# Splits, squares and loads moved ahead of the stages that use them, in a two-layer encoder trunk on eight cores

### Which function is being tuned?

```python
def trunk(x, c, ada_w, ada_b, norm_g, ...):
    cs = silu(c)
    for i in range(2):
        shift, scale, gate = split(cs @ ada_w[i] + ada_b[i], 3)
        h = rms_norm(x, norm_g[i]) * (1 + scale) + shift
        out = even_layer(h, ...) if i == 0 else odd_layer(h, ...)
        x = x + gate * out
    return rms_norm(x, final_g)

def even_layer(h, ...):      # one projection, two local attentions, gate, ev_w_out
    u = h @ ev_w_in
    return concat(neighbourhood(u), window_gqa(u)) * silu(gate_of(u)) @ ev_w_out

def odd_layer(h, ...):       # one projection, latent attention over all keys, gate, mla_w_out
    q_lat, kv_lat, k_rope, gate = split(h @ mla_w_in)
    q, kv = rms_norm(q_lat) @ w_qb, rms_norm(kv_lat) @ w_kvb
    return attention(q, kv, rope(k_rope)) * silu(gate) @ mla_w_out
```

### What was edited?

At the start, the weights of the modulation are loaded ahead of the tokens, and the first two halves are worked on ahead of the token norm. For the second half of the tokens VectorE adds the squares in two operations, and TensorE sums them in two products in place of eight, one slot later. The output weights of layer 0 are loaded in the local stage, and so are the first tokens' activations; the last store is no longer waited for at the end of that stage. The latent key weights are loaded and split, and the latent weights' squares are taken, in the output stage. The first two gate products move from the own stage to the end of the latent stage. The final output weights are split during the last two heads of the latent attention. In the final stage the last head's normalisation runs beside the first products, VectorE takes the lower parts from GpSimd, and the last row tile is handled in two halves. In the local stage two masks share the place of two others.

```diff
...
+            for half in range(2):
+                ada(half)
             for q in range(4):
                 quadrant(0, q)
             for n in range(EARLY):
                 sp.dma_start(bias[:, n], mod.bias_of(n)).then_inc(small_in, 16)
-            for half in range(4):
+            for half in range(2, 6):
                 ada(half)
             weights(0)
-            for half in range(4, 2 * EARLY):
+            for half in range(6, 2 * EARLY):
                 ada(half)
             weights(1)
...
             def sum_squares(i):
-                if i == 3:
-                    pe.wait_ge(rooted, 2)
                 for k in range(KT):
+                    if i == 1 and k == 4:
+                        spread_rstd(0)
                     pe.wait_ge(x_squared, 8 * i + k + 1)
                     nc.tensor.matmul(half_ps(i)[0:1], mod.all_ones[:, 0:1], square_at(i // 2, 2 * (i % 2) + k // 4, k % 4),
                                      start=(k == 0), stop=(k == KT - 1)).then_inc(x_summed, 1)
+
+            def sum_added(i):
+                if i == 3:
+                    pe.wait_ge(rooted, 2)
+                pe.wait_ge(x_added, 2 * (i - 1))
+                for k in range(2):
+                    nc.tensor.matmul(half_ps(i)[0:1], mod.all_ones[:, 0:1], square_at(1, 0, k), start=(k == 0), stop=(k == 1)).then_inc(x_summed, 1)
...
-                    if (g, slot) == (0, 4):
-                        sum_squares(2)
                     if (g, slot) == (0, 5):
+                        sum_added(2)
+                    if (g, slot) == (0, 6):
                         turn_roots(2)
                     if (g, slot) == (1, 0):
                         spread_rstd(2)
-                        sum_squares(3)
                     if (g, slot) == (1, 1):
+                        sum_added(3)
+                    if (g, slot) == (1, 2):
                         turn_roots(3)
-                    if (g, slot) == (1, 2):
+                    if (g, slot) == (1, 3):
                         spread_rstd(3)
...
+            def add_squares(i):
+                both = [xv[:, 1, v] for v in (A11, S1)]
+                dve.wait_ge(x_squared, 8 * (i + 1))
+                nc.vector.tensor_tensor(both[0], both[0], both[1], ALU.add).then_inc(x_added, 1)
+                dve.wait_ge(x_added, 2 * (i - 2) + 1)
+                nc.vector.tensor_tensor(both[0][:, 0:2 * CH], both[0][:, 0:2 * CH], both[0][:, 2 * CH:4 * CH], ALU.add).then_inc(x_added, 1)
...
+            weigh_half(0, 0)
+            weigh_half(0, 1)
             invert_roots(0)
-            weigh_half(0, 0)
+            dve.wait_ge(small_in, 16 * EARLY)
+            add_bias(0)
             normalise_x(0)
...
                         normalise_x(2)
-                        invert_roots(3)
-                        normalise_x(3)
+                        add_squares(3)
...
+                    if (g, slot) == (1, 2):
+                        invert_roots(3)
+                    if (g, slot) == (1, 3):
+                        normalise_x(3)
...
                         part_w(1, 0)
+                        add_squares(2)
...
-        mask_window, mask_second = sb("mask_window", [P, 2, 3 * P]), sb("mask_second", [P, 2, 3 * P])
+        mask_window, mask_second = [x[:].rearrange("p i o c -> p (i o c)")[:, 0:2 * 3 * P].rearrange("p (h c) -> p h c", h=2)
+                                    for x in (mask_edge, mask_inner)]
...
                 if pair == 4:
+                    sp.wait_ge(table_done, TABLES[3])
...
                 for lo, hi in zip(cuts, cuts[1:]):
+                    if pair == PAIRS - 1 and lo:
+                        for pp in range(PB):
+                            sp.wait_ge(stored[pp], so_far(STORES, PAIRS - PB + pp))
+                        sp.dma_start(m.mix_ahead[:].rearrange("p (k c) -> p k c", c=P), m.mixT[:, :, 0:P].rearrange("k p c -> p k c"))\
+                          .then_inc(m.mix_ahead_in, 16)
                     sp.wait_ge(mixed_done, mixed_to[groups_[hi - 1]])
+                    last_cut = pair == PAIRS - 1 and hi == NB
                     sp.dma_start(m.mixT[pair, :, lo * BAND:hi * BAND], mixed[pair % PB][:, lo * BAND:hi * BAND])\
-                      .then_inc(stored[pair % PB], 16)
+                      .then_inc(m.last_stored if last_cut else stored[pair % PB], 16)
                 if pair + PB < PAIRS:
                     load(pair + PB)
-            for pp in range(PB):
-                sp.wait_ge(stored[pp], so_far(STORES, PAIRS - PB + pp))
+                if pair + PB == PAIRS - 1:
+                    sp.dma_start(m.w_ahead[:], a["ev_w_out"]).then_inc(m.w_ahead_in, 16)
...
+            kind, at = ITEMS[i]
+            return m.w_ahead[:, at] if kind == "w" else raw[at % RAW] if at else m.mix_ahead[:]
...
+                if (kind, at) == ("mix", 0):
+                    act.wait_ge(m.mix_ahead_in, 16)
+                elif kind == "mix":
+                    act.wait_ge(raw_in[at % RAW], 16 * (at // RAW + (at % RAW > 0)))
+                elif at == 0:
+                    act.wait_ge(m.w_ahead_in, 16)
+                elif at == 1:
+                    act.wait_ge(m.last_stored, 16)
...
+                if t == K_AT:
+                    act.wait_ge(k_in, 16)
+                    nc.scalar.activation(m.k_hi[:], k_raw[:], ACT.Copy).then_inc(k_raised, 1)
...
+                for piece_ in pieces_of(t):
+                    square_piece(piece_)
...
+                if t == K_AT + 1:
+                    dve.wait_ge(k_raised, 1)
+                    nc.vector.tensor_tensor(m.k_lo[:], k_raw[:], m.k_hi[:].bitcast(FP32), ALU.subtract).then_inc(k_lowered, 1)
...
+            def gate(f, ks):
+                pe.wait_ge(g_lowered, f + 1)
+                pe.wait_ge(own_done, KT * OWN_TILES)
+                for k in ks:
+                    cut = slice(k * P, (k + 1) * P)
+                    x_h, x_l, w_h, w_l = x_hi[:, k, 0:OWN], x_lo[:, k, 0:OWN], m.g_hi[:, f, cut], m.g_lo[:, f, cut]
+                    for i, (lhsT, rhs) in enumerate(((w_h, x_h), (w_h, x_l), (w_l, x_h))):
+                        last = nc.tensor.matmul(m.gate_ps[f][:, 0:OWN], lhsT, rhs, start=(k == 0 and i == 0), stop=(k == KT - 1 and i == 2))
+                if KT - 1 in ks:
+                    last.then_inc(gates_done, 1)
...
+                if c == OWN_STEP:
+                    gate(0, range(KT // 2))
                 sums(c)
-            pe.wait_ge(piece_squared, squared_by[-1])
+            gate(0, range(KT // 2, KT))
             pe.wait_ge(kr_squared, NCH)
             nc.tensor.matmul(norm_ps[:], ones[:], stats[:], start=True, stop=True).then_inc(norm_mm, 1)
+            gate(1, range(KT))
...
-                act.wait_ge(w_in[k % RING], 16 * (k // RING + 1))
-                nc.scalar.activation(w_hi[:, k], w_raw[:, k % RING], ACT.Copy).then_inc(hi_done, 1)
                 round_(0, k)
...
+                if c == NCH - 1:
+                    for k in range(2):
+                        act.wait_ge(m.g_in[k], 16)
+                        nc.scalar.activation(m.g_hi[:, k], m.rows_raw[:, k], ACT.Copy).then_inc(g_raised, 1)
...
-            for f in range(KT):
-                if f:
-                    query(3 * f)
+            for e in range(2 * 3):
+                query(e)
+            for f in range(2, KT):
+                query(3 * f)
                 pe.wait_ge(lo_done, at_of["gate", f])
-                if f >= 2:
-                    pe.wait_ge(gate_kept, f - 1)
+                pe.wait_ge(gate_kept, f - 1)
...
+    W_OUT_AT = {UPH * (HEADS - 2) + 2 * k: k for k in range(KT)}
...
+            def raise_w_out(k):
+                if k == 0:
+                    act.wait_ge(m.w_out_in, 16)
+                    act.wait_ge(slow_mm, len(SLOW))
+                    act.wait_ge(pv_done, (HEADS - QUAD) * UPH)
+                    act.wait_ge(slow_done, len(SLOW))
+                nc.scalar.activation(m.w_out_hi[:, k], m.w_out_raw[:, k], ACT.Copy).then_inc(w_out_raised, 1)
...
+                if u in W_OUT_AT:
+                    k = W_OUT_AT[u]
+                    dve.wait_ge(w_out_raised, k + 1)
+                    nc.vector.tensor_tensor(m.w_out_lo[:, k], m.w_out_raw[:, k], m.w_out_hi[:, k].bitcast(FP32), ALU.subtract)\
+                      .then_inc(w_out_lowered, 1)
...
-                for k in range(KT):
-                    if t == 0:
-                        pe.wait_ge(w_lo_done, k + 1)
-                        pe.wait_ge(lo_done, k + 1)
-                    hi, lo = mix_hi[:, k, t * P:t * P + n], mix_lo[:, k, t * P:t * P + n]
-                    for lhsT, w, first, end in ((hi, w_hi, k == 0, False), (hi, w_lo, False, False),
-                                                (lo, w_hi, False, k == KT - 1)):
-                        for c in range(0, D, CH):
-                            last = nc.tensor.matmul(out_ps[t % 2][0:n, c:c + CH], lhsT, w[:, k, c:c + CH], start=first, stop=end)
-                last.then_inc(out_done, 1)
```

(92 more changed lines are left out.)

336 lines of the change are left out of this document (177 added, 159 removed).

### What did one profiled run look like?

How to read it: one execution, slowest core, us unless ns; L and a number is a source line. 1 busy time by engine, 2 the same in 40 slices (tenths; PEclk the granted TensorE clock), 3 DMA queues, 4 the chain that set the end, 5 groups by cost and what they waited for, 6 DMA issues and landing times. The chain is left out here.

```text
span 1727.8 us, 30899 instructions; the slowest of 8 cores (1685.3 to 1727.8 us)
## 1 busy us (share of the span) xinstructions
PE 1535.9 (89%) x11502; PEld 981.8 (57%) x11502; DVE 1145.4 (66%) x2425; ACT 905.9 (52%) x1891; POOL 367.4 (21%) x322
## 2 busy tenths in 40 slices
PE   5679999999999986889999699996958699999978
PEld 1248844444444434667666478884658466666645
DVE  2877445666666437888999556656957767777644
ACT  3456423334444325768999522213646577777762
POOL 0000022222100013111222000000005355555562
PEclk8788888999999996989999899997979799999998
DMA  9401224565454266665454454433253200000010
GB/s 295 145 25 50 75 74 115 144 179 136 142 151 110 74 136 187 161 162 152 133 162 129 137 168 146 123 110 122 71 162 92 98 1 1 1 1 1 1 37 32
DMA packets 117687, 183.23 MB, mean 106 GB/s; under 512 B 29740, under 2 KB 85436, under 8 KB 109376
## 3 DMA queue, kind: packets, MB, share of 16 engines
q1 hardware_dynamic: 116516, 176.74, 35.8%
q0 software_dynamic: 1024, 4.52, 0.8%
HBM read 135.18 MB, written 45.25 MB: 104 GB/s over the span
## 5 line engine op out<-in xcount | busy, mean ns | idle before, releaser
L701 PE MATMUL pr_ps<-pr_xv,pr_wv 128*128 128x512 f16 x1848 | 420.1, 390 | 0.0
L701 PEld LDWEIGHTS pr_ps<-pr_xv,pr_wv 128*128 128x128 f16 x1848 | 183.3, 100 | 233.7 <-issue 62.8
L2527 POOL TENSOR_TENSOR ml_p_lo<-ml_p_f,ml_p_hi 128x592 f16<-128x592 f32 x128 | 167.3, 1308 | 144.5 <-ACT ml_p_f L2493 144.5
L1486 ACT ACTIVATE lc_probs<-lc_biased,lc_top 128x385 f32<-128x385 f32 (+3 forms) x256 | 148.7, 581 | 24.6 <-DVE lc_top L1510 23.3
L1510 DVE CUSTOM_DVE_ANT_0 lc_biased<-lc_score,lc_table,score_scale 128x385 f32<-128x385 f32 (+3 forms) x248 | 140.1, 565 | 26.5 <-PE lc_score L1416 23.5
L2570 DVE TENSOR_REDUCE ml_peaks<-ml_aux 128x1 f32<-128x512 f32 (+1 forms) x192 | 126.2, 684 | 46.4 <-PE ml_aux L2407 44.5
L1480 ACT ACTIVATE lc_probsT<-lc_probsT_ps 128x384 f32<-128x384 f32 (+1 forms) x256 | 118.1, 462 | 31.8 <-PE lc_probsT_ps L1429 29.9
L1520 DVE TENSOR_SCALAR lc_probs<-lc_probs,lc_rtotal 128x384 f32<-128x384 f32 (+2 forms) x256 | 131.0, 512 | 0.1
L1429 PE MATMUL lc_probsT_ps<-ident_sb,lc_probs 128*128 128x128 f32 (+1 forms) x720 | 116.2, 293 | 15.3 <-DVE lc_probs L1520 14.4
L2490 ACT ACTIVATE ml_p_hi<-ml_scores 128x592 f16<-128x592 f32 x128 | 84.9, 663 | 73.5 <-PE ml_scores L2430 73.1
L1429 PEld LDWEIGHTS lc_probsT_ps<-ident_sb,lc_probs 128*128 128x128 f32 (+1 forms) x720 | 78.5, 143 | 58.1 <-DVE lc_probs L1520 40.9
(11 more groups left out here) (348 smaller groups left out, 3167.3 us busy)
## 6 DMA issues: line engine op xcount, KB each, us to landing
late_w<-in_ada_w SPq DMA_DIRECT2D x64, 256.0 KB, 3.9
pr_w_raw<-in_ev_w SPq DMA_DIRECT2D x12, 1024.0 KB, 8.5
pr_xv<-in_xT SPq DMA_DIRECT2D x8, 1024.0 KB, 13.7
pr_xv<-in_ada_w SPq DMA_DIRECT2D x8, 1024.0 KB, 20.3
lc_v<-na_v_dram SPq DMA_DIRECT2D x64, 128.0 KB, 6.3
o_raw<-mixT SPq DMA_DIRECT2D x16, 512.0 KB, 4.8
o_x<-in_x SPq DMA_DIRECT2D x16, 512.0 KB, 3.6
x<-o_x SPq DMA_DIRECT2D x16, 512.0 KB, 3.1
```

The costliest lines, as they stand in the source:

```text
L701: last = nc.tensor.matmul(dst[:], lhsT[:, k], rhs[:, k], start=(k == 0 and n == 0), stop=(k == 3 and n == 2))
L1486: nc.scalar.activation(probs[:, i % (TL + 1), cols], biased[:, i % 3, cols], ACT.Exp, bias=top[:, i:i + 1], scale=-1.0, accum_out=total[:, ...
L2527: nc.gpsimd.tensor_tensor(p_lo[:, u % 3], p_f[:, u % 2], p_hi[:, u % 3], ALU.subtract).then_inc(lo_done, 1)
```

### What were the times without the change?

| quantity | before |
|---|---|
| median of 3 runs | 1720.84 us (1720.81 to 1728.07) |
| profiled execution, its own time | 1729.6 us |
| span of the slowest core in it (core 4) | 1727.8 us |
| spans of the eight cores | 1685.3 to 1727.8 us |
| mean granted TensorE clock of the cores | 0.927 to 0.951 |
| TensorE matmul busy | 1535.9 us (89%) |
| VectorE busy | 1145.4 us (66%) |
| ScalarE busy | 905.9 us (52%) |

### What was predicted before the run?

TensorE (89% busy) was taken to bound the kernel, idle mostly at joints between stages. Terms summed to 56 us off, less 6 us taken back, so 50 us off: 1671 us, range 1652 to 1690.

### Faster or slower?

Run time went down by 1.3%.

The changed kernel took 1703.78 us (median of four executions; 1701.49 us the fastest) beside 1724.45 us for the kernel before (median of four here). The ratio is 0.9874, with a 95% interval of 0.9832 to 0.9915: faster by 1.3%, where 2.9% was forecast, and outside the range of 1652 to 1690 us. On a second chip the same pair gave 0.9886 (0.9851 to 0.9921). A time here is the median of all executions, in some of which one die ran at a lower clock and took several per cent longer; the ratios leave those out, so it is the ratios that are compared. The profiled execution took 1701.49 us; its slowest core is core 3 with 1699.6 us, and core 4, which the rows of before come from, went from 1727.8 to 1697.5 us.

What follows compares the result with a forecast made beforehand.

Steps and rivals of the forecast that it cites:

- the netting of the square sums: At the start: square sums fall to a quarter, 12 us less TensorE against about 7 us more VectorE; 8 us off.
- reordered first pieces: At the start: the first pieces, worked on in a new order, take 3 us off.
- Out of the local attentions: Into layer 0's output products: weights loaded ahead, store not waited for, only VectorE's eight splits left; 16 us off.
- Into the latents: Before the latent products: 10.0 us wait for split tokens shrinks, the last tile's norm and block's join remain; 5 us off.
- End of the latents and first gates: Squares move away and two gate products fill the scaling: 14 of 18.2 us of waits off.
- The final product: At the end: 10.76 us split wait shrinks, 8 us off; in the tail, the last tile in halves, 2 us off.
- The final weights' splits in the last heads: In the latent attention's last heads: added splits cost little, but not nothing; covered within 6 us taken back.
- The rival named: In-order DMA queue: late tokens or attention loads stall TensorE more than the joints give; 1735 us, chance of slower 0.02.
- a denser TensorE would be granted less: Whole kernel: closing gaps may lower the granted clock, 0.927 on the slowest core; part of 6 us taken back.
- The 6 us that the forecast held back: Whole kernel: 6 us taken back for a lower clock, ScalarE's added squares and the last heads' splits.

### Why was the prediction wrong?

The forecast was 1671 us, 50 us below the kernel before; measured were 20.7 us (1724.45 to 1703.78 us), a ratio of 0.9874. The direction was right, and every joint between stages that was to shrink did shrink. One step had the wrong sign, one cost was taken as nearly nothing, and two gains were sized at about twice what they brought. What follows goes by stretches between fixed points of TensorE's program, each a mean over the eight cores of a trace.

**The main cause of what was measured.** The gain is made at the joints, where weights and tokens are now loaded or split ahead: 30.5 us (8.5 out of the local attentions, 4.4 into the latents, 5.7 from the latents to the end of the own stage, 9.7 ahead of the final product, 2.2 at the tail), plus 3.5 us at the start, and 0.3 us in the wide products and local attentions. These shares are read from where they stand in the traces; no run isolates them. The new way to sum the token squares gives some 8.6 us back, in the stretch from the first 128x128 token product to the first 128x512 product, and the latent attention, with the final weights' splits in it, another 5.5 us. The squares' part was isolated both ways. Alone in the kernel before it made it slower, at a ratio of 1.0065 (1.004 to 1.009). With this part alone undone in the changed kernel the ratio to the kernel before was 0.9814 (0.978 to 0.9847), where the changed kernel whole has 0.9874 (0.9832 to 0.9915) and 0.9886 (0.9851 to 0.9921); these are not all from one chip, each is against the kernel before measured beside it, and the interval of the first overlaps a little with that of the second and ends just below that of the third. The stretch is clearer: 120.0 us with the part undone, against 130.8 and 131.6 us with it on the same chip.

**The step that failed: the netting of the square sums.** Two sums of 7.03 and 8.70 us were to fall to a quarter on TensorE, 12 us less, against about 7 us more on VectorE, for a gain of 8 us. The 8 us gained were 8.6 us lost. The additions had the size said (2.29 + 1.23 us a quarter, 7.0 us in all). TensorE's sums fell by 8.9 us and not 12: 7.03 and 8.70 us became 3.31 and 3.57 us, as they now start behind a wait, at about 1.05 us each in place of 0.59. The 8 us do not follow from the two figures either, whose difference is 5. But the fault is that the two were netted as if they were one engine's time. TensorE's own work did not set the end of this stretch: with TensorE again summing eight products a quarter, in the same later slots, and VectorE adding nothing, it was 4.5 us shorter, not longer. The eight products need only ScalarE's squares, and in the changed kernel those had been done for 12.4 us when VectorE, in its program's order, came to add them. So TensorE stood 7.79 and 3.55 us ahead of the two sums on core 4, and its granted clock fell, from 0.83 to 0.78 from 75 to 130 us and from 0.88 to 0.72 from 130 to 160 us (from 1.00 to 0.84 and 0.86 on cores 6 and 7). The roots, the norm and the splits of the second half each moved a slot later. The stretch took 133.6 in place of 125.0 us. On the chip of the experiments it took 130.8 us with the whole part, 126.3 us with the additions gone but the later slots kept, and 120.0 us with both undone, so additions and slots cost 4.5 and 6.3 us there, to about 1 us.
**Start: 3 us for the reordered first pieces.** Measured 3.5 us (77.3 to 73.8 us). Right, but nothing was left of it while the second half's norm came late: the wide products began at 209.9 us on core 4, 4.9 us later than before.

**Out of the local attentions: 16 us, with nothing left there but VectorE's pace of eight splits.** Measured 8.5 us: 2.4 us from the last local product to the first output product (12.0 to 9.6 us), and 6.1 us behind it, where the five waits for split weights (16.1 us in all, core 4) have become one of 9.7 us. So the pace came as said, but not the join. The first tile's activations, though loaded ahead, can be asked for only when the stores that they read have landed, at 961.47 us, and ScalarE waits 6.9 us for them in the changed kernel. The term left out that load.

```profile
961.47 0.38 SPq L1375 DMA_DIRECT2D mix_ahead<-mixT  x1
...
966.93 1.06 ACT L1742 ACTIVATE o_mix_hi<-mix_ahead 128x1024 fp32r<-128x1024 f32 x1 [6.87 <-DMA mix_ahead<-mixT]
```

**Into the latents: 5 us.** Measured 4.4 us. Right.

**End of the latents and first gates: 14 us off 18.2 us of waiting for squares and for the first gate's weights.** Measured 5.7 us. The way from the last latent product to the first query product shrank from 22.2 to 16.4 us, though two gates' products run in it where one gate's did. Waits remained in it on core 4: 3.6 us for squares, 3.2 us for the first gate's weights, and a new one of 3.3 us for the first query weights. Behind it nothing was gained: 24 products had left the way from the first query to the last gate product, but it took 51.1 us before and 51.2 us after. On core 4 the waits in it grew from 5.4 us (3.1 for query weights, 2.3 for gate weights) to 8.6 us (6.4 and 2.2), about what 24 products take at 0.14 us from one start to the next, an estimate from the trace; that they had covered the arrival and splitting of the next weights fits this, but no run shows it. Without the loads of the query weights of pairs 2 to 7 it took 48.2 us, so the loads are 3 us of it; what holds the rest is open.

**The final product: 8 us ahead of it and 2 us in the tail.** Measured 9.7 and 2.2 us. Right, and a little more.

**The final weights' splits in the last heads, said to cost little, but not nothing.** The latent attention took 5.5 us more (329.2 to 334.7 us). Without VectorE's eight subtractions the latent attention took 330.7 us, and GpSimd's subtraction, which the value products wait for, took 1319 ns on the mean of the last heads instead of 1454 ns (1307 ns before the change). VectorE's own 128x1024 subtraction took 1704 ns there and 1.23 us in the output stage. The two engines hold each other up: five of GpSimd's took 1507 to 2301 ns, all of them begun while VectorE's ran, and the others 1302 to 1312 ns. TensorE's wait for VectorE's peaks of the scores also fell, from 2.1 to 0.4 us, so a part of the 4.0 us is VectorE's queue. The other 1.5 us are open; ScalarE's copies are all that is left of the splits there. The Trainium skill, page "SBUF — State Buffer", section "SBUF: two separate sides", says that VectorE with two operands in SBUF and GpSimd take a shared pair of ports in turn, each for a whole instruction. By that rule it is the one that begins second that takes longer, and the trace agrees, operation by operation: with the subtractions gone GpSimd is back at 1319 ns.

**The rival named.** The DMA queue's order was to be what turns the sign. It did not: the first token product came 3.5 us earlier, and the local attentions took 304.6 us against 304.1 us before. That a denser TensorE would be granted less, another fear, did not come either: the cores' mean granted clock is 0.936 to 0.956, where it was 0.927 to 0.951.

Corrected for these steps, the sum is 3.5 - 8.6 + 8.5 + 4.4 + 5.7 + 9.7 + 2.2 - 5.5 = 19.9 us, and the mean span fell by 20.1 us. The 6 us that the forecast held back for the clock and the small costs about cover the 5.5 us of the last heads. The rest of the miss is 16.6 us for the squares (8 us gained became 8.6 us lost), 7.5 us out of the local attentions and 8.3 us around the first gates, less some 2 us that came in at the other joints and in what was held back.

### What carries over to other kernels?

Ahead of netting work taken from one engine against work given to another, read who waits for whom at that place. Here products that needed only a finished ScalarE result cost less than the same result by way of a full VectorE queue, which was a wait for everything behind it in TensorE's program order. When work is moved out of a stage's start into a gap elsewhere, ask which load or split it may have been covering there. Work put on VectorE beside a GpSimd subtraction is priced by what it does to GpSimd, too.

### What did the runs show of the hardware?

The granted clock was 0.81 over a stretch in which TensorE was never idle, on some cores and not on others of the same execution. The windows of 205 to 260 us in the kernel before, first core 4, then core 2:

```profile
205.00:260.00 55.00, 55.00 (x214) 22.97 (x212) 21.35 (x34) 15.52 (x36) 11.50 (x16) 0.81 0.30 89
```

```profile
205.00:260.00 55.00, 54.49 (x256) 24.86 (x254) 29.16 (x46) 20.99 (x53) 17.05 (x23) 1.00 0.39 116
```

Core 4 did 214 products in the 55 us and core 2 did 256. Cores 0, 1, 4 and 5 had 0.81 there and cores 2, 3, 6 and 7 had 1.00; in the changed kernel's trace cores 0 to 5 had 0.81 and cores 6 and 7 had 1.00. In the trace of the kernel before the last wide product began at 641.7 us on core 4 and at 618.3 us on core 2, which is more than the whole change is worth, so the slowest core is one that had this clock. The Trainium skill, page "TensorE: Matmul & The Clock Gate", section "Seeing it yourself", tells of a limiter at 13/16 of the clock for the whole die once three of its cores run dense products. The 0.81 here agrees with its level. That it takes the whole die does not hold here: in the kernel before, each die (cores 0 to 3, cores 4 to 7) had two cores at 0.81 and two at 1.00, and the measurement decides.

Such a clock makes a forecast from one core's rows unsafe by some 20 us, and it is why stretches are compared here on the mean of the cores. The means are not quite alike either, with four such cores before and six after. On cores 6 and 7, which had 1.00 in both traces, the stretch from the first token product to the first 128x512 one grew from 122.9 to 130.8 us, by 7.9 us where the mean has 8.6 us.
